# Six of 121 weight transfers issued as 120 rows and 8 rows, in a hybrid decoder layer

**Profiler page.** How to read it: one execution, slowest core, us unless ns; L and a number is a source line. 1 busy time by engine, 2 the same in 40 slices (tenths; PEclk the granted TensorE clock), 3 DMA queues, 4 the chain that set the end, 5 groups by cost and what they waited for, 6 DMA issues and landing times.

```text
span 406.9 us, 5653 instructions; the slowest of 8 cores (401.7 to 406.9 us)
## 1 busy us (share of the span) xinstructions
PE 375.9 (92%) x2328; PEld 225.5 (55%) x2328; DVE 100.4 (25%) x240; ACT 104.8 (26%) x224; POOL 21.2 (5%) x32
## 2 busy tenths in 40 slices
PE   3476999999999999999999999999999999967886
PEld 3165683755747474747657857774774444423444
DVE  3566211531341423121213130223200110000301
ACT  3821506052242314132232132132311110000211
POOL 0493100000000000000000000000000000000000
PEclk9887999999999999999899898988999999999999
DMA  7999999999999999999999999999989999999992
GB/s 207 328 336 337 345 330 339 344 333 326 348 343 335 340 346 340 339 338 330 341 337 321 324 342 338 329 322 309 318 279 297 341 342 348 340 338 341 345 340 107
DMA packets 19464, 132.12 MB, mean 325 GB/s; under 512 B 2160, under 2 KB 2800, under 8 KB 3952
## 3 DMA queue, kind: packets, MB, share of 16 engines
q1 hardware_dynamic: 19440, 131.76, 96.7%
HBM read 131.49 MB, written 0.26 MB: 324 GB/s over the span
## 4 chain that ended last, share of the span: by engine, by line
PE 75%; DMA 17%; DVE 4%; SPq 1%; ACT 1%; issue 1%; DVEq 0%
PE acc L853 37%; DMA w_st<-w_stream 17%; PE acc L857 9%; PE acc L859 8%; PE acc L858 8%; PE tp L949 6%; PE sc L971 1%; DVE w_lo L606 1%; PE sc L981 1%; PE yv L1008 1%; PE tp L1056 1%; PE tp L1090 1%; DVE causal L611 1%; PE yv L998 1%; PE sc L984 1%
## 5 line engine op out<-in xcount | busy, mean ns | idle before, releaser
L853 PE MATMUL acc<-w_st,h_own 128*64 128x512 f32 x512 | 124.7, 621 | 5.5 <-DMA w_st<-w_stream 5.5
L853 PEld LDWEIGHTS acc<-w_st,h_own 128*64 128x64 f32 x512 | 34.3, 140 | 64.7 <-issue 61.8
L857 PE MATMUL acc<-hT,w_hi 128*128 128x256 f32 x160 | 47.3, 295 | 5.6 <-DVE w_lo L606 5.6
L606 DVE TENSOR_TENSOR w_lo<-w_st,w_hi 128x512 fp32r<-128x512 f32 x72 | 45.6, 695 | 5.5 <-ACT w_hi L459 5.2
L859 PE MATMUL acc<-hT,w_lo 128*128 128x256 f32 x160 | 46.3, 289 | 0.0
L858 PE MATMUL acc<-hT,w_hi 128*128 128x256 f32 x160 | 46.2, 289 | 0.0
L949 PEld LDWEIGHTS tp<-fold,chunk 128*128 128x128 f32 x248 | 31.0, 197 | 19.9 <-issue 19.1
L459 ACT ACTIVATE w_hi<-w_st 128x512 fp32r<-128x512 f32 x72 | 39.2, 619 | 7.1 <-DMA w_st<-w_stream 7.1
L857 PEld LDWEIGHTS acc<-hT,w_hi 128*128 128x128 f32 x160 | 31.9, 200 | 12.9 <-issue 12.9
L857 PE MATMUL acc<-w_hi,hT 128*128 128x256 f32 x128 | 37.7, 294 | 0.0
L858 PE MATMUL acc<-w_lo,hT 128*128 128x256 f32 x128 | 36.9, 288 | 0.0
(11 more groups left out here) (148 smaller groups left out, 247.0 us busy)
## 6 DMA issues: line engine op xcount, KB each, us to landing
w_st<-w_stream SPq DMA_DIRECT2D x121, 1024.0 KB, 16.5
w_st<-w_stream SPq DMA_DIRECT2D x3, 512.0 KB, 8.4
xr<-x_rest SPq DMA_DIRECT2D x2, 768.0 KB, 10.9
own_sb<-x_own SPq DMA_DIRECT2D x1, 538.5 KB, 4.5
w_st<-w_stream SPq DMA_DIRECT2D x2, 256.0 KB, 26.5
small_sb<-small SPq DMA_DIRECT2D x1, 256.0 KB, 12.5
out_y<-gated SPq DMA_DIRECT2D x1, 128.0 KB, 4.6
out_y<-gated SPq DMA_DIRECT2D x2, 64.0 KB, 1.6
```

Source lines behind the costliest of these rows:

```text
L606: dve.tensor_tensor(w_lo[:, u % RING, piece(i)], w_st[:, u % RING, piece(i)], w_hi[:, h % PARTS, piece(i)].bitcast(F32), ALU.subtract).the ...
L853: return pe.matmul(out_[rows, :], lhs, w_st[:, u % RING, cols], start=first, stop=last)
L857: pe.matmul(out_, lhs[0], rhs[0], start=start, stop=False)
```

**Old kernel.**

- time, median of 3 runs: 406.42 us (406.3 to 407.47)
- the profiled execution: its own time, and span of its slowest core: 408.78 us, 406.9 us (core 0)
- spans of the eight cores: 401.7 to 406.9 us
- busy share of the span: PE, PEld, DVE, ACT, POOL: 92%, 55%, 25%, 26%, 5%
- q1, the queue of SyncE's transfers: share of 16 DMA engines' span, MB, packets: 96.7%, 131.76, 19440
- instruction queues q8 and q14: share, MB, packets: 0.3% and 0.0%, 0.31 and 0.04, 19 and 5
- chain that ended last: PE, DMA, DVE: 75%, 17%, 4%

**Reference program.**

```python
h = rms_norm(x, pre_norm_g[i])
proj = jnp.einsum('bsd,dn->bsn', h, w_in[i])
(q_a, k_a, v_a, z_a, f_a, q_b, k_b, v_b, z_b, g_a, g_b) = jnp.split(proj, cuts, axis=-1)
...
y_a = forgetting_attention(q_a, k_a, v_a, log_f) * jax.nn.silu(z_a)
y_a = jnp.einsum('bsc,cd->bsd', y_a, w_o_fox[i])
...
y_b = sliding_window_sink_attention(qr, kr, v_b, sinks[i]) * jax.nn.silu(z_b)
y_b = jnp.einsum('bsc,cd->bsd', y_b, w_o_swa[i])
merged = jax.nn.sigmoid(g_a) * y_a + jax.nn.sigmoid(g_b) * y_b
out = jnp.einsum('bsd,de->bse', merged, w_out[i])
x = x + rms_norm(out, post_norm_g[i])
e = jnp.einsum('bsp,pd->bsd', p[i].astype(x.dtype), w_ple[i])
gate = jax.nn.sigmoid(jnp.einsum('bsd,de->bse', x, w_ple_gate[i]))
x = x + gate * e
```

**Modification.** Units 11, 32, 53, 74, 95 and 116 are issued as two transfers, rows 0 to 119 and rows 120 to 127. Sixteen engines take 8 rows each of a whole unit. The first of the two transfers is for fifteen engines with 8 rows each, the second for eight engines with one row each. Both count on the buffer's semaphore, so the waits on a buffer count 16 more from such a unit on.

```diff
+CUT, IN_TWO = 15 * P // 16, (11, 32, 53, 74, 95, 116)
...
             else:
-                eng.wait_ge(w_loaded[u % RING], 16 * (u // RING + (u % RING > 0)))
+                eng.wait_ge(w_loaded[u % RING], 16 * (u // RING + (u % RING > 0) + sum(v <= u and v % RING == u % RING for v in IN_TWO)))
...
                 if u < U_END - 1:
-                    sp.dma_start(w_st[:, u % RING, :], w_stream[u]).then_inc(w_loaded[u % RING], 16)
+                    for rows in (slice(0, CUT), slice(CUT, P)) if u in IN_TWO else (slice(0, P),):
+                        sp.dma_start(w_st[rows, u % RING, :], w_stream[u, rows]).then_inc(w_loaded[u % RING], 16)
```

**Forecast.** The prediction took the weight stream to bound the kernel. Relief was worth about nothing and the loaded engines cost a little after slack: 406.4 + 0.3 = 406.7 us, range 404.6 to 408.7.

**Outcome.** New time over old: 1.0483, so slower.

| | before | after |
|---|---|---|
| time, median | 406.36 us (405.78 to 407.47) | 426.11 us (425.8 to 426.92) |
| ratio, 95% interval | | 1.0483 (1.0463 to 1.0502) |
| spans of the eight cores in the profiled execution | 401.7 to 406.9 us | 410.9 to 424.1 us |

A forecast was written before the change was run, and what follows sets the result against it.

The forecast's parts named there:

- What bounds the kernel: Whole kernel: the weight stream was taken as the bound, with the sixteen DMA engines busy at 343 GB/s from 140 to 180 us.
- Relief of the engine that gets no row of the 120: End of the stream: taking 48 rows, 5% of its load, off one engine was claimed to be worth about nothing.
- The price of the loaded engines: Eight engines with six more rows each: 0.38 us a row, 2.3 us in all, of which 0.4 us stays after absorption.
- The slack that was to absorb it: From 300 to 310 us: 1.7 us of idle engine time was to absorb most of 1.9 us, five of six rows.
- The six more issues: Extra issues for the cut units: claimed to run far ahead of need, with 16.5 us from issue to landing.
- The strongest way to the other side: Mid-stream, slowest core: relieved engine lags and sets TensorE's 14.2 us of waits; 404.3 us. Faster by over 0.3%: chance 0.21.

**Why the prediction was wrong.**

**The outcome.** The six cut units made the kernel slower by 19.75 us (406.36 to 426.11 us). The main cause is that a transfer cut along the partitions of SBUF can itself be slow, and slows what moves beside it: around each cut unit a packet of 8 KB holds its engine for 0.61 us on average instead of 0.38, and all sixteen engines stay busy at 222 GB/s instead of 345. With the 120-row transfers alone, rows 120 to 127 left out, the kernel took 427.92 us. How slow such a transfer is depends on where its rows land: six extra transfers of the same 64 rows on sixteen engines took the kernel to 426.24 us when they went to partitions 0 to 63 and to 415.29 us when they went to 32 to 95. Nothing else differed between these two. That the 120 rows are slow for the same reason, and that the reason is engines in one another's way as they write, is argued below and not shown.

**What bounds the kernel: right.** The stream of weights was taken for the bound, and it is. It is the waits for weights that grow with the dips in its rate, ScalarE's from 7.1 to 39.9 us and TensorE's from 14.2 to 29.3 us.

**Relief of the engine that gets no row of the 120 is worth nothing: not refuted.** The end of the stream before showed fourteen engines at work in the last us before the last landing. Nothing in the runs shows a gain from the relief. No run measured the relief alone, and in the kernel after it is hidden under the loss.

**The price of the loaded engines: the step that failed.** The prediction priced the change by the rows that each engine carries: six more rows of 0.38 us on eight of them, 2.3 us at most. That takes a row to cost the same however a transfer is shaped. With the units cut at row 64, where no engine carries a row more than before, the kernel still took 426.88 us; and with six extra transfers of 60 rows on fifteen engines, at partitions 32 to 91, it took 415.30 us, as with 64 rows on sixteen. So load and number of engines were not the price. The term that was missing altogether is the slower packet: by the rates in the dip the eight rows of an engine take, as an estimate, 8 x (0.61 - 0.38) = 1.8 us longer, and in all 3.3 us a unit were lost.

**The slack that was to absorb it: too small and met too late.** The 1.7 us of idle engines from 300 to 310 us were counted against 1.9 us, the price of five of the six units. The slack was indeed used (share 0.83 before, 0.98 after). But only four of the dips come before it, the fifth stands between 307 and 328 us in the page of the kernel after. And by 300 us the stream was already 6 to 9 us behind: by the views by stretch core 5 had moved 323 GB/s on average since the start, against 330 on the slowest core before and 333 on core 5 before, 2.1 to 3.0 MB more.

**The six more issues cost nothing: right.** With the same six units cut by columns, 1920 and 128 of 2048, the kernel took 405.42 us beside 405.35 for the kernel before. A second issue and a second completion are free here.

**The strongest way to the other side was on the wrong side.** Only a gain at a lagging engine was weighed, 404.3 us, and that figure lies outside the stated range, which began at 404.6. The way that mattered, a slower transfer, had no term and no price, and the range up to 408.7 us left no room for one.

**The mechanism, as far as it is shown.** Shown: for 64 rows the partitions alone make a difference of 10.95 us, with the source addresses the same; the 120-row transfers, without the 8 rows, cost all of it (427.92 us); a second transfer and completion for a unit cost nothing (405.42 us), nor does the step from sixteen engines to fifteen with four rows each (415.30 us). Not shown: that the 120 rows are slow by their partitions, as they were not run at other ones. Their source rows are dealt out otherwise than in a whole unit too, eight in a run to an engine if the deal is in order, and no run parts the two. Which engine writes which row is in no record of this trace. The Trainium skill gives the map: "SBUF — State Buffer", section "Door 1: The DMA port swizzle", has 16 ports, four neighbouring partitions share one, partitions 32 apart share one and 64 apart do not. The Trainium skill's page "DMA: Bandwidth & Descriptors", section "The descriptor swizzle", says that in a transfer of 128 partitions each engine writes one port. If the rows are dealt out in order, eight neighbouring ones to each of fifteen engines, then by this map engines 0 and 4 start on the same port, as do 1 and 5, and so on; with four neighbouring rows each, engines 0 and 8 do for 64 rows at 0 to 63, and none do at 32 to 95. That deal is an assumption. The measured cases agree with it: 120 rows, 64 at 0 and the two halves of 64 slow, 64 at 32 and 60 at 32 not. The number of ports alone would not do, as rows 0 to 119 reach all 16 by the map. In one point the measurement goes against the first of these pages, the Trainium skill's "SBUF — State Buffer", in its section "Can I just issue two DMAs to hit both halves?". It holds that only a transfer over all 128 partitions reaches all 16 ports. With 64 rows at 32 to 95 among the whole units, ten us of the stream ran at 342 GB/s, the rate of whole units, where the same rows at 0 to 63 brought it to 264.

**What stays open.** The longer packets give, as an estimate, 1.8 us of the 3.3 us of a cut unit, and 1.0 of the 1.8 us of 64 rows at partitions 0 to 63; the 6 to 9 us that the stream was behind after four dips, 1.5 to 2.2 each, agree with the first. The rest goes with engines out of step. At the end of the stream the busy share of the engines fell from 0.88 to 0.46 within one us before the change, and thinned out over 12 us after it. The last wait for weights ended 4.9 us later (403.77 beside 398.90 us), for a unit that took 32.3 us to land, and TensorE then had 16.0 us of work left instead of 3.8. How a slow transfer sets engines apart, and why one core lost little (405.5 us beside 423.8 in the same execution with the 120 rows alone), was not measured.

**What to carry to other kernels.**

Cut a large load along its columns, or leave it whole, before you cut it along partitions: in this kernel, bound by its stream, a column cut kept its rate, and a row cut cost 3.3 us for each 1 MB unit with 120 and 8 rows and 3.6 us with 64 and 64. If a load must have fewer rows than 128, try where it begins; 64 rows from partition 32 on cost the kernel 1.8 us less than from partition 0 on. When a plan balances the load of DMA engines by their bytes, first price the new shape by the rate that it will get. A slice of the profile with a full DMA share and a rate well below its neighbours can be the sign of such a transfer.

**What the runs showed of the hardware that was not expected.**

- A DMA share of 1.00 is not a rate: 222 and 345 GB/s were both moved at a share of 1.0 by the same sixteen engines.
- The slowdown reaches beyond the transfer that brings it. Ten us of a dip hold 2.2 MB at 222 GB/s, and the 120-row transfer is 0.98 MB.
- The engines are still out of step at the end, about ten us behind the last dip: the last 1.3 MB, from 404 us on, took 12 us in place of 4.
- Cores with the same program lose differently: 410.9 to 424.1 us in one execution after the change, 401.7 to 406.9 us before.
